# Sums of squares in the projection stage: two full-fp32 products against four rounded ones on squares split in two

## The chip, the cores and the metric

The kernel runs on one core of one Trainium2 chip. The metric is the device time of one execution in microseconds (us); lower is better. A core has a matrix engine (TensorE, PE in the profile, its weight loads PEld), a vector engine (VectorE, DVE), a scalar engine (ScalarE, ACT), GpSimd (POOL), and SyncE (SP), which here issues the DMAs of the stage.

## The reference

One layer of an encoder over 1024 tokens of 1024 features. The part that matters is the input projection and the norms on its results:

```python
h = rms_norm(x, norm_mix_g)
proj = h @ w_in                       # (1024, 6048)
qa, ka, va, cq, ckv, kr, qc, kc, vc, gates = split(proj)
qa = rms_norm(qa.reshape(b, s, 2, A_HEADS, 64), g)    # the same for ka, qc, kc: sums of squares over 64 features
q  = rms_norm(cq, cq_g) @ w_uq
kv = rms_norm(ckv, ckv_g) @ w_ukv     # 256 features in ckv
k  = rms_norm(concat(k_nope, rope(kr)), g)            # over 96 features
```

Three attention branches, a merge and a mixture of 16 experts follow; the change does not touch them.

## The kernel before, in words

The first stage (`project`, up to about 645 us of the span) makes the projection. The activations are kept transposed, features on partitions and tokens along the row. Each fp32 operand is kept as a rounded part (type fp32r, made by ScalarE) and a low part (the value less its rounded part, made by VectorE), and a product is three rounded matmuls: high by high, high by low, low by high.

The stage goes over 30 blocks of 128 features by 1024 tokens, in the order `cq0 cq1 cq2 ckv0 ckv1 qa0 qa1 kr0 qa2 qa3 qr0 ka0 kn0 ka1 qr1 ka2 kn1 qn0 ka3 kn2 qn1 qc0 kn3 qn2 qc1 qn3 qc2 qc3 kc0 vc0`. Most are products of the whole input: 8 steps over 128 input features, each of six 512-column matmuls (L957, L959, L961 for two halves). A `kn` block has 2 such steps and a `qn` or `qr` block 3. A block's result lies in one of three PSUM buffers PB (block number modulo 3). After the blocks come 56 plus 8 rows of matmuls (L1025 to L1027) for the gates and the values.

19 of the blocks (the list `SUMMED`: the qa, ka, qc, kc, ckv and kn blocks) need, for every token, the sum of their squares over the features. For such a block b:

- ScalarE squares PB[b % 3] into `sq[b % 2]` (`square`, L602).
- TensorE multiplies `sq` by a matrix of ones into the single PSUM buffer SS (`after_one`, L973). Two matmul calls of full fp32 stand there, each of which is two passes in the trace, so four records a block. Their semaphore is `sums`. SS must be free of its last reader: of VectorE's `a` (L829) or, after a kn block, of its `v` (L827).
- ScalarE makes the inverse root (`inverse_root`, L646, L648, L654: logarithm, exponential, square). For a kn block it waits for VectorE's copy of the sum first (`v`).
- VectorE corrects it and applies it (`scale`: `a` L829, `r` L832, and `t` L840, which frees PB).
- ScalarE rounds the result (`hi`, L629), VectorE makes its low part (`lo`, L801), and SyncE stores both (`store`, L361 to L370).

Every engine runs its instructions in a written order. In turn n, with b = n - 1, ScalarE does the square of b, the rounding of new weights (`w_hi`), `hi` of block b - 1 and the inverse root of b. VectorE does the low parts of weights (`w_lo`), `lo` of b - 1, and `scale` of b. TensorE puts the sums of block n - 1 inside the product of block n: behind 3 of its 8 steps, or 5 where block n - 1 is a kn, qn or qr block. Where block n itself is a kn, qn or qr block, the sums of n - 1 come behind its whole product (`after_two` for block n - 2 stands just ahead of them: the token sums of a cq, qr or qn block, L1006). So in the sequences ka2 kn1 qn0, ka3 kn2 qn1 and qc0 kn3 qn2, the sums of the ka or qc block and those of the kn block behind it are apart by the 3 steps of the qn product only.

Of the kernel before, what the change touches and what calls it, by code (L numbers as in the profile page):

```python
# [17 lines left out]
F32 = mybir.dt.float32  # L18
F32R = mybir.dt.float32r
I32 = mybir.dt.int32  # L20
U32 = mybir.dt.uint32
ALU = mybir.AluOpType
ACT = mybir.ActivationFunctionType
AX = mybir.AxisListType

P = 128
SEQ = 1024
# [97 lines left out]
def zone(nc, first, last):  # L125

    return Place(nc, ZONE + int(first * KB), ZONE + int(last * KB))
# [12 lines left out]
def project(nc, flags, ident, x, positions, g_mix, w_in, g_a, g_cq, w_uq, g_ckv, w_ukv, g_b, g_c, inv_freq, rq, D, keys_in, small_in):  # L140
# [7 lines left out]
    kinds = [b[0] for b in blocks]  # L148
# [18 lines left out]
    def split_in(n):  # L167

        return [n + 2] if n < 26 else [2 * n - 24, 2 * n - 23] if n < 29 else [34] if n == 29 else []
# [7 lines left out]
    SUMMED = HEADS64 + ("ckv0", "ckv1", "kn")  # L177
# [6 lines left out]
    def nth(group, b):  # L184

        return sum(k in group for k in kinds[0:b + 1])

    splits, squares = [], []
    for n in range(1, NB + 1):
        b, c = n - 1, n - 2  # L190
# [6 lines left out]
    square_no = {b: i + 1 for i, b in enumerate(squares)}  # L197
# [5 lines left out]
    def stage_at(b):  # L203

        return (nth(STAGED, b) - 1) % 2
# [21 lines left out]
    with ExitStack() as st:  # L227
        sb = zone(nc, 0, 56)
        sq = [sb(f"sq{i}", [P, SEQ]) for i in range(2)]
        r0 = sb("r0", [P, SEQ])  # L230
# [9 lines left out]
        sb = zone(nc, 56, 206)  # L240
# [3 lines left out]
        WL = sb("WL", [P, 8, 1024], F32R)  # L244
        raw = [sb(f"w_raw{i}", [P, 1024]) for i in range(3)]
        p_out = [sb(f"p_out{i}", [P, 512]) for i in range(3)]
        ones64 = sb("ones64", [P, P])
        ones128 = sb("ones128", [P, P])
        swap = sb("swap", [P, P])
        ones2 = sb("ones2", [P, 2])  # L250
        ones4 = sb("ones4", [P, 4])
# [3 lines left out]
        eps = sb("eps", [P, 1])  # L255
        quarter_turn = sb("quarter_turn", [P, 1])
        neg_half = sb("neg_half", [P, 64])
        ss = sb("ss", [P, T])
        var = sb("var", [P, T])
        rs = sb("rs", [P, T])  # L260
# [5 lines left out]
        SS = st.enter_context(nc.psum_tensor("SS", [P, 1024], F32))  # L266

        S = {n: flags.enter_context(nc.semaphore("p_" + n)) for n in
             ("x_in0 x_in1 x_in2 x_in3 x_in4 x_in5 x_in6 x_in7 g_in pos_in gains_in raw0 raw1 raw2 consts cols angles quarter tables "
              "ssq var rstd h ht_ps ht_hi ht_lo w_hi w_lo mm row sq ev ln r0 asq hi lo sums perm vturn tok krsum "  # L270
              "krss tokc v a r t rx ru rot vev p_out sent0 sent1 sent2 st0 st1 rk rk_in rt pool_own").split()}
        raw_in = [S[f"raw{i}"] for i in range(3)]
        sent = [S[f"sent{i}"] for i in range(3)]
# [6 lines left out]
        halves = [slice(512 * h, 512 * h + 512) for h in range(2)]  # L280
# [26 lines left out]
        with nc.Block() as block:  # L307
# [144 lines left out]
            def _(pool):  # L452
# [7 lines left out]
                def part(ins):  # L460

                    own.step(ins)
                    own.wait()
# [5 lines left out]
                part(nc.gpsimd.memset(eps[:], EPS))  # L469
                part(nc.gpsimd.memset(quarter_turn[:], TWO_PI / 4))  # L470
                part(nc.gpsimd.memset(ones128[:], 1.0))
                for const in (ones64, ones2, ones4, swap):
                    part(nc.gpsimd.memset(const[:], 0.0))
                for i in range(2):
                    part(nc.gpsimd.memset(ones64[64 * i:64 * i + 64, 64 * i:64 * i + 64], 1.0))
                    part(nc.gpsimd.memset(ones2[64 * i:64 * i + 64, i:i + 1], 1.0))
                for i in range(4):
                    part(nc.gpsimd.memset(ones4[32 * i:32 * i + 32, i:i + 1], 1.0))
# [5 lines left out]
                for h in range(A_HEADS):  # L484
                    i, hh = divmod(h, 2)
                    part(nc.gpsimd.memset(factor[64 * hh:64 * hh + 64, i:i + 1], -A_DIM ** -0.5 / A_SLOPES[h] / 128))
                for h in range(C_HEADS):
                    i, hh = divmod(h, 2)
# [18 lines left out]
                ang, turns, part = sinT[:], krot[:], cosT[:]  # L507
# [30 lines left out]
            def _(act):  # L538
# [40 lines left out]
                def sq_free(b):  # L579

                    if b < 2:
                        return
                    k = kinds[b - 2]
                    if k in SUMMED:
                        act.wait_ge(S["sums"], nth(SUMMED, b - 2))
                    elif k in TOKENS:
                        act.wait_ge(S["tok"], nth(TOKENS, b - 2))
                    elif k == "kr":
                        act.wait_ge(S["krsum"], 1)
                    else:  # L590
                        act.wait_ge(S["vturn"], 1)

                def square(b):
                    k = kinds[b]
                    if k in TURNED:
                        act.wait_ge(S["rot"], nth(TURNED, b))
                        src = krot if k == "kr" else tv
                    else:
                        act.wait_ge(S["mm"], b + 1)
                        sq_free(b)  # L600
                        src = PB[b % 3]
                    nc.scalar.activation(sq[b % 2][:], src[:], ACT.Square).then_inc(S["sq"], 1)  # L602

                def copy(b):
                    act.wait_ge(S["mm"], b + 1)
                    sq_free(b)
                    nc.scalar.activation(sq[b % 2][:], PB[b % 3][:], ACT.Copy).then_inc(S["ev"], 1)
# [92 lines left out]
                for n in range(1, NB + 1):  # L700
                    b = n - 1
# [51 lines left out]
            def _(dve):  # L753
# [11 lines left out]
                def h_lo(t):  # L765
                    at = slice(t * P, (t + 1) * P)
                    for g in range(2):
                        dve.wait_ge(S["ht_hi"], 2 * t + g + 1)
                        nc.vector.tensor_tensor(hT_lo[:, 4 * g:4 * g + 4, at], SS[:, halves[g]].rearrange("p (k w) -> p k w", k=4),
                                                hT_hi[:, 4 * g:4 * g + 4, at].bitcast(F32), ALU.subtract).then_inc(S["ht_lo"], 1)  # L770
# [105 lines left out]
                h_lo(6)  # L876
                normalise(7)
                h_lo(7)
                for n in range(1, NB + 1):
                    b = n - 1  # L880
                    if kinds[b] in ("cq", "qn"):
                        lo(b)
                    for q in split_in(n):
                        w_lo(q)
                    if n >= 2:
                        c = n - 2
                        if kinds[c] == "ckv1":
                            lo(c - 1)
                            lo(c)
                        elif kinds[c] in HEADS64 or kinds[c] in ("kn", "qr"):  # L890
                            lo(c)
                    if kinds[b] in TURNED:
                        turn(b)
                    if kinds[b] in NORMED:
                        scale(b)
                    if kinds[b] == "vc":
                        dve.wait_ge(S["vturn"], 1)
                        dve.wait_ge(st_out[stage_at(b)], 16 * stored(b, False))
                        nc.vector.tensor_copy(st_hi[stage_at(b)][:], SS[:]).then_inc(S["vev"], 1)
# [10 lines left out]
            def _(pe):  # L910
# [22 lines left out]
                def sums_free(b):  # L933

                    earlier = [c for c in range(b) if kinds[c] in HEADS64 + ("ckv1", "kr", "vc", "qr", "kn")]
                    if not earlier:
                        return
                    c = earlier[-1]
                    if kinds[c] == "kn":
                        pe.wait_ge(S["v"], nth(("kn",), c))  # L940
                    elif kinds[c] in TURNED:
                        pe.wait_ge(S["ru"], nth(TURNED, c))
                    elif kinds[c] == "vc":
                        pe.wait_ge(S["vev"], 1)
                    else:
                        pe.wait_ge(S["a"], nth(NORMED, c))
# [18 lines left out]
                def after_one(b):  # L965

                    k = kinds[b]
                    if k in SUMMED:
                        pe.wait_ge(S["sq"], square_no[b])
                        if k != "ckv1":  # L970
                            sums_free(b)
                        for h in range(2):
                            mm = nc.tensor.matmul(SS[:, halves[h]], (ones128 if k in ("ckv0", "ckv1") else ones64)[:], sq[b % 2][:, halves[h]],  # L973
                                                  start=(k != "ckv1"), stop=(k != "ckv0"))
                        mm.then_inc(S["sums"], 1)
                    elif k in TURNED:
                        pe.wait_ge(S["ev"], nth(COPIED, b))
                        sums_free(b)
                        for h in range(2):
                            mm = nc.tensor.matmul(SS[:, halves[h]], swap[:], sq[b % 2][:, halves[h]], start=True, stop=True)  # L980
                        mm.then_inc(S["perm"], 1)
                    elif k == "vc":
                        pe.wait_ge(S["ev"], nth(COPIED, b))
                        sums_free(b)
                        for t in range(T):
                            at = slice(t * P, (t + 1) * P)
                            mm = nc.tensor.transpose(SS[:, at], sq[b % 2][:, at], ident[:])
                        mm.then_inc(S["vturn"], 1)
# [1565 lines left out]
```

## Time and profile before

| what | value |
|---|---|
| time, median of 3 runs | 2162.89 us (2158.89 to 2164.55) |
| the profiled execution: its time | 2162.81 us |
| its span in the trace | 2161.0 us |
| PE busy | 1958.9 us (91%) |
| DVE busy | 1357.2 us (63%) |
| ACT busy | 1089.5 us (50%) |
| mean granted clock of TensorE | 0.954 |

[...] In a row of the timeline the first two numbers are the start and the length in us; "x4" says how many records were merged, and the brackets give the idle time ahead of the row and who ended it. The length of merged matmuls reaches over the start of the next row, because matmuls are pipelined: the distance of two starts is the cost. In a row of the windows each engine's busy time is followed by its count of instructions.

### The profile page before, as it was taken

To read this page: it belongs to the slowest core of one execution; us is meant where nothing else is said; L and a number is where in the kernel's file an instruction comes from. 1 tells how busy PE (TensorE), PEld (TensorE's weight loads), DVE (VectorE), ACT (ScalarE), POOL (GpSimd) and SP (SyncE) were. 2 spreads that over 40 slices of the span, in tenths; PEclk is the share of its full clock that TensorE was granted. 3 is DMA by queue.
4 is the path that set the end of the run, shared out by engine and by line. 5 is a ranking of instruction groups with operands and counts; after the bars stand their busy time and mean duration, and the time that the engine had idled before them with its cause. 6 is when DMAs were issued, how large, how long until landed. Compare 5 with 4: busy or idle time off the path is not lost. (4 is left out here: it accounts for less than half of the span.)

```text
span 2161.0 us, 31719 instructions
## 1 busy us (share of the span) xinstructions
PE 1958.9 (91%) x10106; PEld 1637.8 (76%) x10106; DVE 1357.2 (63%) x2061; ACT 1089.5 (50%) x1542; POOL 161.1 (7%) x158
## 2 busy tenths in 40 slices
PE   7999999999998898899979779998059999999997
PEld 7877777888886777688869668887048888888885
DVE  4346544120003887899965543443989999999994
ACT  4355544221112776566657611110147888888784
POOL 3300002000000000000000000000011211111110
PEclk9999999999998999999999899999579999999998
DMA  4146578343521532101144343331469999999993
GB/s 156 36 110 177 142 191 241 117 137 105 221 72 58 176 92 73 34 32 39 40 148 137 99 155 117 133 119 69 165 226 393 398 395 398 388 399 397 400 395 96
DMA packets 210005, 393.18 MB, mean 182 GB/s; under 512 B 32616, under 2 KB 111720, under 8 KB 209264
## 3 DMA queue, kind: packets, MB, share of 16 engines
q1 hardware_dynamic: 205184, 374.98, 49.1%
q0 software_dynamic: 4752, 17.30, 3.1%
q8 instruction: 40, 0.66, 0.1%
q14 instruction: 29, 0.24, 0.0%
HBM read 317.21 MB, written 75.01 MB: 181 GB/s over the span
## 5 line engine op out<-in xcount | busy, mean ns | idle before, releaser
L2450 DVE TENSOR_TENSOR e_lo<-raw,e_hi 128x1024 fp32r<-128x1024 f32 x384 | 463.5, 1267 | 34.8 <-ACT e_hi L2404 32.9
L2404 ACT ACTIVATE e_hi<-raw 128x1024 fp32r<-128x1024 f32 x384 | 389.2, 1066 | 46.8 <-PE Gps L2342 17.6
L786 DVE TENSOR_TENSOR WL<-w_raw,WH 128x1024 fp32r<-128x1024 f32 (+1 forms) x52 | 61.9, 1193 | 250.1 <-ACT WH L576 250.1
L1025 PE MATMUL PB<-WH,hT_hi 128*128 128x512 f32 x448 | 174.3, 389 | 0.0
L1026 PE MATMUL PB<-WL,hT_hi 128*128 128x512 f32 x448 | 174.3, 389 | 0.0
L1027 PE MATMUL PB<-WH,hT_lo 128*128 128x512 f32 x448 | 174.3, 389 | 0.0
L671 ACT ACTIVATE p_out<-PB 128x512 f32<-128x512 f32 x64 | 38.3, 598 | 248.2 <-PE PB L1027 229.5
L957 PE MATMUL PB<-hT_hi,WH 128*128 128x512 f32 (+1 forms) x368 | 122.7, 394 | 7.0 <-ACT nstat L665 5.0
L1396 PE MATMUL PS<-kb,q 96*128 96x512 f32 x384 | 105.6, 411 | 9.7 <-ACT e L1528 8.5
L959 PE MATMUL PB<-hT_lo,WH 128*128 128x512 f32 (+1 forms) x368 | 113.3, 368 | 0.0
L961 PE MATMUL PB<-hT_hi,WL 128*128 128x512 f32 (+1 forms) x368 | 112.5, 366 | 0.0
L1538 ACT ACTIVATE va<-PTr 128x1024 fp32r<-128x1024 f32 x64 | 65.5, 1024 | 91.2 <-PE PTr L1367 91.2
L1367 PE MATMUL PTr<-ident,e 128*128 128x128 f32 x768 | 101.1, 275 | 3.1 <-DVE va L1704 2.2
L1361 PE MATMUL PS<-ka,q 128*128 128x512 f32 x256 | 76.6, 437 | 23.7 <-DVE small L1613 18.9
L1025 PEld LDWEIGHTS PB<-WH,hT_hi 128*128 128x128 f32 x448 | 84.1, 188 | 17.6
L1026 PEld LDWEIGHTS PB<-WL,hT_hi 128*128 128x128 f32 x448 | 84.1, 188 | 17.4
L1027 PEld LDWEIGHTS PB<-WH,hT_lo 128*128 128x128 f32 x448 | 84.1, 188 | 17.4
L1951 PE MATMUL BR<-mw_hi,oT_hi 128*128 128x512 f32 x192 | 79.4, 414 | 17.7 <-DVE merged L2104 10.6
L957 PEld LDWEIGHTS PB<-hT_hi,WH 128*128 128x128 f32 x368 | 70.8, 195 | 28.8 <-issue 9.5
L1367 PEld LDWEIGHTS PTr<-ident,e 128*128 128x128 f32 x768 | 85.4, 141 | 6.2 <-issue 1.8
L1500 ACT ACTIVATE e<-scores,small 128x1024 f32<-128x1024 f32 x64 | 72.9, 1141 | 26.5 <-DVE small L1616 22.1
L1396 PEld LDWEIGHTS PS<-kb,q 96*128 96x128 f32 x384 | 68.2, 191 | 21.7 <-issue 10.2
(330 smaller groups left out, 4393.4 us busy)
## 6 DMA issues: line engine op xcount, KB each, us to landing
raw<-in_w_exp_gate SPq DMA_DIRECT2D x128, 512.0 KB, 5.5
raw<-in_w_exp_up SPq DMA_DIRECT2D x128, 512.0 KB, 6.8
raw<-in_w_exp_down SPq DMA_DIRECT2D x128, 512.0 KB, 5.9
w_raw<-in_w_in SPq DMA_DIRECT2D x47, 512.0 KB, 4.9
s_sig<-p_out SPq DMA_DIRECT2D x48, 256.0 KB, 2.0
msig<-s_sig SPq DMA_DIRECT2D x48, 256.0 KB, 3.0
q<-s_qa SPq DMA_DIRECT2D x32, 256.0 KB, 4.2
q<-s_qc SPq DMA_DIRECT2D x32, 256.0 KB, 2.7
```

What stands on the lines that cost most here:

```text
L957: nc.tensor.matmul(PB[b % 3][:, cols], WH[:, w, at], high[:, base + k, cols], start=(k == 0), stop=False)
L959: nc.tensor.matmul(PB[b % 3][:, cols], WH[:, w, at], rest[:, base + k, cols], start=False, stop=False)
L961: mm = nc.tensor.matmul(PB[b % 3][:, cols], WL[:, w, at], high[:, base + k, cols], start=False, stop=(k == kk - 1))
L1025: nc.tensor.matmul(bank, top, WH[:, w, cols], start=(k == 0), stop=False)
L1026: nc.tensor.matmul(bank, top, WL[:, w, cols], start=False, stop=False)
L1027: mm = nc.tensor.matmul(bank, low, WH[:, w, cols], start=False, stop=last)
L1361: mm = nc.tensor.matmul(PS[m][:, cols], qa[:, h, m, s, :], ka[:, m * A_HEADS + h, cols], start=(s == 0), stop=(s == 1))
L1367: mm = nc.tensor.transpose(PT[:, b * P:(b + 1) * P], src[:, b * P:(b + 1) * P], ident[:])
L1396: mm = nc.tensor.matmul(PS[h % 2][:, cols], qb[0:B_QK, h, a, :], kb[:, 2 * h + b, cols], start=(i == 0), stop=(i == 2))
L1951: mm = nc.tensor.matmul(BR[h][:], l[b][:, at], r[b * OK + k][:, halves[h]], start=(n == 0), stop=(n == 3 * OK - 1))
L2404: nc.scalar.activation(e_hi[s % SPLIT][:], raw[(KT + SLOTS * j + s) % RAW][:], ACT.Copy).then_inc(S["w_hi"], 1)
L2450: nc.vector.tensor_tensor(e_lo[s % SPLIT][:], raw[at][:], e_hi[s % SPLIT][:].bitcast(F32), ALU.subtract)\
```

## The change

The squares of the 19 blocks are split into a rounded part and a low part, and four rounded matmuls take the place of two full-fp32 ones.

- ScalarE runs the square twice from PSUM: into `sq[b % 2]` as before and then, rounded, into one new buffer `sq_hi`. The second one waits for `sums` and `sq_lo` of the summed block before it, since `sq_hi` is single.
- VectorE subtracts `sq_hi` from `sq` in place (`sq_lo` lies on the same memory as `sq`), as the first instruction of the block's turn, ahead of `w_lo`, `lo` and `scale`.
- TensorE waits for `sq_lo` where it waited for `sq`, and runs ones by `sq_hi` on both halves and ones by `sq_lo` on both halves, accumulated in SS.
- GpSimd fills one more 128x128 matrix of ones at the start.

```diff
@@ project, ScalarE, square(b)
                     nc.scalar.activation(sq[b % 2][:], src[:], ACT.Square).then_inc(S["sq"], 1)
+                    if k in SUMMED:
+                        act.wait_ge(S["sums"], nth(SUMMED, b) - 1)
+                        act.wait_ge(S["sq_lo"], nth(SUMMED, b) - 1)
+                        nc.scalar.activation(sq_hi[:], src[:], ACT.Square).then_inc(S["sq_hi"], 1)
@@ project, VectorE
+                def square_lo(b):
+
+                    dve.wait_ge(S["sq_hi"], nth(SUMMED, b))
+                    nc.vector.tensor_tensor(sq_lo[b % 2][:], sq[b % 2][:], sq_hi[:].bitcast(F32), ALU.subtract).then_inc(S["sq_lo"], 1)
+
                 for n in range(1, NB + 1):
                     b = n - 1
+                    if kinds[b] in SUMMED:
+                        square_lo(b)
                     if kinds[b] in ("cq", "qn"):
                         lo(b)
@@ project, TensorE, after_one(b)
                     if k in SUMMED:
-                        pe.wait_ge(S["sq"], square_no[b])
+                        pe.wait_ge(S["sq_lo"], nth(SUMMED, b))
                         if k != "ckv1":
                             sums_free(b)
+                        one = (ones128r if k in ("ckv0", "ckv1") else ones64)[:]
                         for h in range(2):
-                            mm = nc.tensor.matmul(SS[:, halves[h]], (ones128 if k in ("ckv0", "ckv1") else ones64)[:], sq[b % 2][:, halves[h]],
-                                                  start=(k != "ckv1"), stop=(k != "ckv0"))
+                            nc.tensor.matmul(SS[:, halves[h]], one, sq_hi[:, halves[h]], start=(k != "ckv1"), stop=False)
+                        for h in range(2):
+                            mm = nc.tensor.matmul(SS[:, halves[h]], one, sq_lo[b % 2][:, halves[h]], start=False, stop=(k != "ckv0"))
                         mm.then_inc(S["sums"], 1)
@@ buffers
-        ones64 = sb("ones64", [P, P])
+        ones64 = sb("ones64", [P, P], F32R)
+        ones128r = sb("ones128r", [P, P], F32R)
+        sb2 = zone(nc, 196, 200)
+        sq_hi = sb2("sq_hi", [P, SEQ], F32R)
+        sb2 = zone(nc, 0, 8)
+        sq_lo = [sb2(f"sq_lo{i}", [P, SEQ], F32R) for i in range(2)]
```

## Rows read from the trace of the kernel before

**Rows 1.** The page, busy time of TensorE's matmuls and weight loads, of DVE, ACT and POOL.

```profile
PE 1958.9 (91%) x10106; PEld 1637.8 (76%) x10106; DVE 1357.2 (63%) x2061; ACT 1089.5 (50%) x1542; POOL 161.1 (7%) x158
```

**Rows 2.** A window: length, busy PE, PEld, DVE, ACT, POOL, clock, DMA share, GB/s.

```profile
240.00:280.00 40.00, 37.54 (x164) 27.75 (x163) 22.94 (x25) 22.20 (x29) 0.00 (x0) 1.00 0.65 173
```

**Rows 3.** Groups of instructions by line, from 0 to 700 us.

```profile
L973 PE MATMUL SS<-sq,ones 128*128 128x512 f32 x76 | 38.8, 635 | 2.8 <-DVE av L829 2.1 <-ACT sq L602 0.7
...
L602 ACT ACTIVATE sq<-PB 128x1024 f32<-128x1024 f32 x26 | 26.5, 1019 | 34.7 <-PE PB L961 34.7
L801 DVE TENSOR_TENSOR st_lo<-tv,st_hi 128x1024 f32<-128x1024 f32 x19 | 23.2, 1224 | 13.4 <-ACT st_hi L629 13.3
```

**Rows 4.** Timeline of PE around the sums of ckv0.

```profile
77.75 1.88 PE L973 MATMUL SS<-sq,ones 128*128 128x512 f32 x4
...
79.93 0.63 PE L959 MATMUL PB<-hT_lo,WH 128*128 128x512 f32 x2
80.40 0.62 PE L961 MATMUL PB<-hT_hi,WL 128*128 128x512 f32 x2
```

**Rows 5.** Timeline of PE: sums of ka0, kn0, ka1, ka2, kn1.

```profile
175.80 1.95 PE L1006 MATMUL PB<-ones,sq 128*128 128x4 f32 x16 [0.21 <-ACT sq L602]
177.60 2.73 PE L973 MATMUL SS<-sq,ones 128*128 128x512 f32 x4
...
187.88 1.88 PE L973 MATMUL SS<-sq,ones 128*128 128x512 f32 x4
...
197.81 1.88 PE L973 MATMUL SS<-sq,ones 128*128 128x512 f32 x4
...
217.19 1.96 PE L973 MATMUL SS<-sq,ones 128*128 128x512 f32 x4
...
223.96 1.96 PE L973 MATMUL SS<-sq,ones 128*128 128x512 f32 x4 [0.69 <-DVE av L829]
226.44 0.73 PE L957 MATMUL PB<-hT_hi,WH 128*128 128x512 f32 x2 [0.53 <-DVE tv L840]
```

**Rows 6.** Timeline of ACT: square of the turned qr0; square of kn1.

```profile
174.70 1.04 ACT L602 ACTIVATE sq<-tv 128x1024 f32<-128x1024 f32 x1
...
222.46 1.01 ACT L602 ACTIVATE sq<-PB 128x1024 f32<-128x1024 f32 x1
```

**Rows 7.** Timeline of DVE: last scaling of kn0; first and last of ka2.

```profile
197.10 1.28 DVE L840 SCALAR_TENSOR_TENSOR tv<-PB,col,av 128x1024 f32<-128x1024 f32 x1
...
222.59 1.22 DVE L829 SCALAR_TENSOR_TENSOR av<-SS,av 128x1024 f32<-128x1024 f32 x1 [5.05 <-ACT av L654]
...
225.10 1.28 DVE L840 SCALAR_TENSOR_TENSOR tv<-PB,col,av 128x1024 f32<-128x1024 f32 x1
```

**Rows 8.** Timeline of ACT, waits for DMAs late in the stage.

```profile
308.10 1.03 ACT L629 ACTIVATE st_hi<-PB 128x1024 fp32r<-128x1024 f32 x1 [6.62 <-DMA s_qb<-st_lo]
...
328.37 1.06 ACT L576 ACTIVATE WH<-w_raw 128x1024 fp32r<-128x1024 f32 x1 [13.63 <-DMA w_raw<-in_w_in]
```

**Rows 9.** Timeline of PE: waits late in the stage, and the sums of qc3.

```profile
292.72 1.92 PE L1006 MATMUL PB<-ones,sq 128*128 128x2 f32 x16 [1.52 <-DVE st_lo L801]
...
313.84 1.98 PE L973 MATMUL SS<-sq,ones 128*128 128x512 f32 x4 [0.70 <-ACT sq L602]
...
329.55 1.22 PE L957 MATMUL PB<-hT_hi,WH 128*128 128x512 f32 x2 [5.03 <-ACT nstat L665]
...
336.62 1.88 PE L973 MATMUL SS<-sq,ones 128*128 128x512 f32 x4
```

**Rows 10.** Timeline of DVE: last scaling of qc2.

```profile
335.29 1.28 DVE L840 SCALAR_TENSOR_TENSOR tv<-PB,col,av 128x1024 f32<-128x1024 f32 x1
```

**Rows 11.** Windows of PE: length, PE busy, granted clock, DMA share, GB/s.

```profile
176.00:184.00 8.00, 8.00 (x33) 0.79 0.93 261
223.00:230.00 7.00, 5.78 (x22) 1.00 0.16 30
...
326.00:338.00 12.00, 8.45 (x23) 0.72 0.83 242
```

More of the change, by code:

```diff
@@ L269, in project @@
              ("x_in0 x_in1 x_in2 x_in3 x_in4 x_in5 x_in6 x_in7 g_in pos_in gains_in raw0 raw1 raw2 consts cols angles quarter tables "
-              "ssq var rstd h ht_ps ht_hi ht_lo w_hi w_lo mm row sq ev ln r0 asq hi lo sums perm vturn tok krsum "
+              "ssq var rstd h ht_ps ht_hi ht_lo w_hi w_lo mm row sq sq_hi sq_lo ev ln r0 asq hi lo sums perm vturn tok krsum "
               "krss tokc v a r t rx ru rot vev p_out sent0 sent1 sent2 st0 st1 rk rk_in rt pool_own").split()}
@@ L471, in _ @@
                 part(nc.gpsimd.memset(ones128[:], 1.0))
-                for const in (ones64, ones2, ones4, swap):
-                    part(nc.gpsimd.memset(const[:], 0.0))
+                part(nc.gpsimd.memset(ones128r[:].bitcast(F32), 1.0))
+                for const in (ones64[:].bitcast(F32), ones2[:], ones4[:], swap[:]):
+                    part(nc.gpsimd.memset(const, 0.0))
                 for i in range(2):
-                    part(nc.gpsimd.memset(ones64[64 * i:64 * i + 64, 64 * i:64 * i + 64], 1.0))
+                    part(nc.gpsimd.memset(ones64[64 * i:64 * i + 64, 64 * i:64 * i + 64].bitcast(F32), 1.0))
                     part(nc.gpsimd.memset(ones2[64 * i:64 * i + 64, i:i + 1], 1.0))
```

## The prediction

> **What bounds the kernel now.** I read the page first: TensorE's matmuls are busy for 91% of the span, so a microsecond taken from them is worth a microsecond wherever they really are the last to end [rows 1]. All edits lie in the projection blocks, so only the stretch from 70 to 360 us counts; behind it come rows of matmuls that follow on without a gap, and I pass a shift at 358 us on to the end unchanged. Next, a window of that stretch: from 240 to 280 us PE is busy for 37.5 of 40 us, while VectorE and ScalarE work for 23 and 22 [rows 2]. PE bounds, but small gaps are open. Then the groups by line: the sums L973 are 76 records, which is 19 blocks by four passes, with 38.8 us busy and only 2.8 us of waiting ahead of them; VectorE's `a` ended 2.1 of it [rows 3]. The rest I read from the timelines, where the distance of two starts is the cost.
>
> **Term 1, the products.** Sums begin at 77.75 and the second product group behind them at 79.93, 2.18 us later [rows 4]. One such product group costs 0.46 (79.93 to 80.40), 0.23 for a 512-column rounded matmul, so the four full-fp32 passes cost 2.18 - 0.46 = 1.72 us. Four rounded matmuls should cost 4 x 0.227 = 0.91. Gain: 0.81 us a block, 19 x 0.81 = 15.4 us in all, if nothing waits. No trace shows a rounded matmul with ones as weights; between 0.91 and 1.72 I take 0.91, as all product rows have the same shape and type.
>
> **Term 2, work added.** 19 squares on ScalarE at 1.02 us (the next starts 0.9 later) and 19 subtractions on VectorE at 1.22 us [rows 3], together 19 and 23 us, on engines with 17 us free in those 40. Throughput hides it. The question is order: the sums now wait for square (1.0), rounded square (1.0), subtraction (1.2), 3.5 us with the handovers, where they waited for 1.0. Where the sums stand behind 3 full steps of the next product, PE has 3 x 6 x 0.227 = 4.1 us of cover, just enough. The one more fill on GpSimd is free: its constants are ready long before the first sums.
>
> The subtraction of block b also stands behind everything that VectorE has to do for the block before it, `a`, `r` and `t`, and these hang on that block's own sums. That makes a loop from sums to sums. Its length, from ka2 and kn1: sums start at 217.19 [rows 5], ScalarE is through with the inverse root and reaches the square of kn1 at 222.46 [rows 6], VectorE's `a` starts at 222.59 and `t` ends at 225.10 + 1.28 = 226.38 [rows 7]. The rounded square is then done (222.46 + 0.9 + 1.0), so the subtraction follows `t` and ends at 227.60; PE starts 0.15 after its releaser (`a` ended 223.81, the sums started 223.96), so 227.75. That is 10.56 us behind the sums of ka2, and 9.75 with sums that are 0.81 shorter. Before, PE waited for `a` only.
>
> Against that loop, how soon does PE ask?
>
> - **ka2 and kn1** (likewise ka3 and kn2, qc0 and kn3): 0.91 of sums and 3 product steps of 1.36 are 5.0 us. It waits 4.75 us. From the sums of ka2 to the product of ka3 it took 226.44 - 217.19 = 9.25 [rows 5]; now 9.75 + 0.91 = 10.66. So each such pair loses 1.4 us with both savings counted.
> - **ka0 and kn0**: 5 steps, PE asks at 0.91 + 6.8 = 7.7, waits 2.0, and the distance goes from 187.88 - 177.60 = 10.28 (with a piece at half clock) to 9.75: a gain of 0.5.
> - **kn0 and ka1**: `t` of kn0 ends at 198.38 [rows 7], because a kn block has `v` as well; with the subtraction and handover 199.75, which is 11.87 behind the sums of kn0, 11.06 with shorter sums, against 9.93 before: a loss of 1.1, PE waiting 1.9.
> - **qr0 and qr1**: the token sums waited 0.21 for ScalarE's square of the turned block [rows 5, 6]. ScalarE now runs the rounded square of the ka block ahead of that one, 0.9 more, and PE waits for it: 0.9 lost, twice.
>
> **The sum up to qc0.** Six groups (ckv0 to qa3) give -4.9 us, qr0 takes 0.9: -4.0 at ka0's sums. kn0: -4.5. ka1: -3.4. ka2: -0.8 + 0.9, -3.3. Pair with kn1: -1.9. Pair with kn2: -0.5.
>
> **From 280 to 330 us PE is not the bound.** ScalarE waits 6.62 us for a store of qn2 to leave its buffer, and 13.63 us for a weight load that SyncE issues only behind a store of eight DMAs (qc1) [rows 8]; PE's own waits of 1.52, 0.70 and 5.03 us hang on that chain [rows 9]. It starts at the low part `lo` of qc0, and the change adds no instruction inside it: the blocks whose turns it passes through are qn2 and qn3, which are not summed. In front of `lo` of qc0 the subtraction of kn3 is put: +0.9, less 0.8 for shorter sums, so -0.4 there and at 329.55. No SyncE instruction is added or moved. Later sums of qc1 and qc2 (2 us each, the subtraction behind `lo`) and the third pair's 1.4 are covered by the 5.03 us, of which about 2 are left. Then qc3: `t` of qc2 ends at 336.57 [rows 10], subtraction and handover give 337.94 where PE had 336.62 [rows 9]: +1.3, giving +0.9. The sums of qc3 and kc0 give back 1.6. The balance without the clock is **-0.7 us**: 15.4 won, and all of it spent on waits.
>
> **Term 3, the clock.** [...] The new waits of 4.75 are nearest to the 5.03 one, so I count a fall behind each: for kn1 and kn2 between 1.7 and 3.4, taken as 2.6, together 5.1. Behind kn3 it falls into the covered stretch. The two token waits of 1.1 us are like the row at 175.80: half clock there stretches the sums by 0.9, the rest lies in waits: 1.8. The 2 us waits at kn0 and ka1: 0.8 (one fall of 1.7 at even odds). Around kn3 and qc3: 1.0. Bounds for all: 0, if no wait brings a fall, and 19, if every one brings the dearest (5 x 3.4 + 1.8). I take 8.7, which gives -0.7 + 8.7 = **+8.0 us**.
>
> [...]
>
> **The number.** The profiled execution took 2162.8 us (span 2161.0), within 0.1 of the median of 2162.89. 2162.8 + 8.0 = 2170.8, say 2171.
>
> **The rivals.**
>
> - *The low parts come in time (faster).* If VectorE reached the subtraction before PE asks, every block would keep its 0.81: 2162.8 - 15.4 = 2147. The point from which it decides is the 5.0 us (7.7 at kn0) after which PE asks, against the 9.75 of the loop. For it speaks the cover at the groups outside those sequences, which keep their gain; against it that `a`, `r`, `t` stand ahead of the subtraction in VectorE's order, and nothing in the diff moves them. Chance 0.06.
> - *The waits come but the clock holds (no change).* 2162.8 - 0.7 = 2162. For: the full clock behind the waits at 224 us; against: the fall behind 5.03 us. Chance 0.22.
> - *The clock swings behind every wait (slower still).* About ten waits of 1 us and more, where there were two: -0.7 + 19 = 18, 2181. [...] Chance 0.15.
> - *The rounded products save nothing*, costing 0.43 each as the fp32 passes do: the waits stay about the same and the 15.4 is missing where PE is the bound, 2180 to 2186. Chance 0.03; the product rows speak against it.
> - My own case, 2166 to 2175, has 0.5. What is left, 0.04, I split over no change and faster.
>
> 0.3% is 6.5 us, about what a measurement of this kernel can tell from no change, so the border is at 2169.4. Of my case about 0.37 lies above it. Slower: 0.37 + 0.15 + 0.03 = 0.55. Same: 0.13 + 0.22 + 0.02 = 0.37. Faster: 0.08. The range, 2161 to 2179, takes in the case of a steady clock and part of the swinging one; my own case alone is 2166 to 2175.
>
> **What would show it.** In the trace after: (1) the sums as 76 records with a start-to-start of 0.23 us; (2) waits of PE ahead of the sums of kn1, kn2 and kn3 of 4 to 5 us, and of about 2 at kn0 and ka1, ended by the subtraction; (3) the subtraction starting as `t` of the block before ends; (4) the late wait of 5 us down to 2 to 3.5; (5) half-clock slices behind the long waits, and the first row of the gate matmuls 5 to 10 us later than 357.8. Wrong would be: waits ahead of those sums under 2 us, a clock that stays at full behind them, or a start of the rows earlier than 355.

## The result, and the profile after

The changed kernel takes 2169.91 us (median of 6 runs, 2167.36 to 2173.14) against 2161.19 us (median of 6 runs, 2158.89 to 2164.55): 1.004 times the time before, 95% interval 1.0027 to 1.0053, or 8.7 us more. The profiled execution took 2171.0 us, its span 2169.2.

The page's first part answers to [rows 1]:

```profile
PE 1952.4 (90%) x10106; PEld 1645.8 (76%) x10106; DVE 1378.7 (64%) x2080; ACT 1107.3 (51%) x1561; POOL 164.5 (8%) x159
```

Busy time is the time with an instruction in work. TensorE has 6.5 us less of it and the time is longer, so what was won went into waits. It is 6.5 and not the 15.4 of the cheaper products, as more matmuls ran at half clock, where each costs 0.43 us for 0.23 (shown with the windows below): the mean granted clock from 60 to 375 us is 0.95 where it was 0.98, and half clock takes an estimated 8.0 us more of busy time there (14.5 for 6.5, from windows of 1 us, under term 3 below). VectorE and ScalarE have 19 instructions more each.

The sums of ckv0 in the timeline of PE of the kernel after, beside [rows 4]:

```profile
78.19 0.61 PE L991 MATMUL SS<-sq_hi,ones128r 128*128 128x512 f32 x2
78.64 0.62 PE L993 MATMUL SS<-sq_lo,ones128r 128*128 128x512 f32 x2
79.09 0.62 PE L974 MATMUL PB<-hT_hi,WH 128*128 128x512 f32 x2
```

From 78.19 to 79.09 the four rounded products take 0.90 us, where the four fp32 passes took 1.72.

Who made PE wait in the stage (the waits of the kernel after, 60 to 370 us: us in total, times, longest), beside the brackets in [rows 3, 9]:

```profile
PE SS L991 <- DVE sq_lo L892: 17.9, 6, 4.3
PE PB L974 <- ACT nstat L675: 3.7, 1, 3.7
PE PB L1025 <- ACT sq L608: 2.3, 2, 1.2
```

The sums waited 2.8 us in all before, and wait 17.9 us for the subtraction now. Where these waits lie, in the timeline of PE after, beside [rows 5, 9]:

```profile
172.04 2.70 PE L1025 MATMUL PB<-ones,sq 128*128 128x4 f32 x16 [1.12 <-ACT sq L608]
174.60 1.20 PE L991 MATMUL SS<-sq_hi,ones 128*128 128x512 f32 x2
...
185.06 0.73 PE L991 MATMUL SS<-sq_hi,ones 128*128 128x512 f32 x2
...
196.87 1.20 PE L991 MATMUL SS<-sq_hi,ones 128*128 128x512 f32 x2 [2.42 <-DVE sq_lo L892]
...
216.22 2.53 PE L1025 MATMUL PB<-ones,sq 128*128 128x4 f32 x16 [1.20 <-ACT sq L608]
218.60 1.20 PE L991 MATMUL SS<-sq_hi,ones 128*128 128x512 f32 x2
...
229.07 0.72 PE L991 MATMUL SS<-sq_hi,ones 128*128 128x512 f32 x2 [2.55 <-DVE sq_lo L892]
...
245.43 0.72 PE L991 MATMUL SS<-sq_hi,ones 128*128 128x512 f32 x2
...
255.06 1.22 PE L991 MATMUL SS<-sq_hi,ones 128*128 128x512 f32 x2 [4.34 <-DVE sq_lo L892]
...
272.92 0.72 PE L991 MATMUL SS<-sq_hi,ones 128*128 128x512 f32 x2
...
282.55 1.22 PE L991 MATMUL SS<-sq_hi,ones 128*128 128x512 f32 x2 [4.34 <-DVE sq_lo L892]
...
321.06 0.73 PE L991 MATMUL SS<-sq_hi,ones 128*128 128x512 f32 x2 [3.01 <-DVE sq_lo L892]
...
334.63 1.22 PE L974 MATMUL PB<-hT_hi,WH 128*128 128x512 f32 x2 [3.72 <-ACT nstat L675]
...
342.84 0.74 PE L991 MATMUL SS<-sq_hi,ones 128*128 128x512 f32 x2 [1.20 <-DVE sq_lo L892]
```

The rows of L991 are the sums of ka0, kn0, ka1, ka2, kn1, ka3, kn2, qc0, kn3, qc2 and qc3; the two of L1025 are the token sums, and L974 at 334.63 is a product behind the late wait. The six waits for `sq_lo` make up the 17.9 us; qc1, which is not shown, had none. A pair of rounded matmuls that takes about 1.20 instead of 0.6 to 0.7 ran at half clock: so did five of these groups of sums (174.60, 196.87, 218.60, 255.06, 282.55; the granted clock is 0.50 from 174 to 179, 197 to 200, 218 to 223, 255 to 258 and 283 to 285 us). Against [rows 5] the sums of ka0 come 3.0 us earlier (174.60 for 177.60) and those of ka2 1.4 later (218.60 for 217.19): between the two the saving is gone. What holds the subtraction back stands in the timeline of DVE after, beside [rows 7]:

```profile
224.08 1.23 DVE L839 SCALAR_TENSOR_TENSOR av<-SS,av 128x1024 f32<-128x1024 f32 x1 [5.72 <-ACT av L664]
...
226.60 1.28 DVE L850 SCALAR_TENSOR_TENSOR tv<-PB,col,av 128x1024 f32<-128x1024 f32 x1
227.80 1.21 DVE L892 TENSOR_TENSOR sq_lo<-sq,sq_hi 128x1024 fp32r<-128x1024 f32 x1
```

It follows `t` of ka2 (226.60) without a gap, ends at 229.01, and the sums of kn1 start at 229.07. The clock, in windows of PE after (length, PE busy, granted clock, DMA share, GB/s), beside [rows 11]:

```profile
176.00:184.00 8.00, 8.00 (x29) 0.76 0.70 196
223.00:230.00 7.00, 4.45 (x17) 0.91 0.24 52
250.00:262.00 12.00, 7.66 (x28) 0.86 0.57 153
```

The granted clock is a share of TensorE's full clock. Read in windows of 1 us from 60 to 375 us, it is 1.00 or 0.50 in every trace here, with values between only at the two ends of a stretch at 0.50; such a stretch is what "half clock" means. What it costs, in rounded matmuls of the same trace (timeline of PE; then windows, as above):

```profile
79.09 0.62 PE L974 MATMUL PB<-hT_hi,WH 128*128 128x512 f32 x2
79.55 0.61 PE L976 MATMUL PB<-hT_lo,WH 128*128 128x512 f32 x2
...
176.45 1.05 PE L974 MATMUL PB<-hT_hi,WH 128*128 128x512 f32 x2
177.30 1.05 PE L976 MATMUL PB<-hT_lo,WH 128*128 128x512 f32 x2
```

```profile
78.00:83.00 5.00, 5.00 (x24) 1.00 0.38 108
174.00:179.00 5.00, 5.00 (x14) 0.50 0.96 267
```

Two of them take 0.46 us at 1.00 and 0.85 at 0.50, so one costs 0.23 or 0.43. In the window from 250 to 262, 2 x 0.14 x 12 = 3.4 us ran at half clock, behind a wait of 4.34. The window at 176 stood at 0.79 before, too.

The end of the stage's projection blocks is read at the first matmul of the gates (one line of the code in each trace; the first time in the row is its start). It is not the mark of the prediction: the 357.8 there is the first row of the values, which stand ahead of the gates and take 11.8 us in both traces. That mark is at 362.5 now. "End of the stage" below means the first matmul of the gates; its rows themselves go on to 673.6 us before, and not to about 645 as written further up. After:

```profile
L1044 PE MATMUL PB<-WH,hT_hi x448: 389/389/389, 374.3 to 678.2; 128*128 128x512 f32 x150
```

Before:

```profile
L1025 PE MATMUL PB<-WH,hT_hi x448: 389/389/389, 369.6 to 673.6; 128*128 128x512 f32 x150
```

So of the 8.2 us between the two spans, 4.7 were there at the end of the stage, and 3.5 came behind it, where no instruction differs. Both kernels were traced twice more for that, below.

### The profile page after: what moved, and what is told of

It reads as the page before. It is cut to its first block and busy times, and to the rows that moved or that the text cites. A ratio compares the mean times of both kernels' runs of the same rounds, so it can differ in the third digit from the quotient of the medians.

```text
span 2169.2 us, 31779 instructions
## 1 busy us (share of the span) xinstructions
PE 1952.4 (90%) x10106; PEld 1645.8 (76%) x10106; DVE 1378.7 (64%) x2080; ACT 1107.3 (51%) x1561; POOL 164.5 (8%) x159
## 5 line engine op out<-in xcount | busy, mean ns | idle before, releaser
L974 PE MATMUL PB<-hT_hi,WH 128*128 128x512 f32 (+1 forms) x368 | 117.7, 381 | 4.2 <-ACT nstat L675 3.7
L974 PEld LDWEIGHTS PB<-hT_hi,WH 128*128 128x128 f32 x368 | 72.1, 198 | 18.0 <-ACT nstat L675 4.1
```

Source lines behind the costliest of these rows:

```text
L974: nc.tensor.matmul(PB[b % 3][:, cols], WH[:, w, at], high[:, base + k, cols], start=(k == 0), stop=False)
```

## The experiments

The theory: the subtraction of a block stands in VectorE's order behind `a`, `r` and `t` of the block before; in the sequences with kn blocks PE asks for the sums sooner than that, waits, and loses clock behind the wait. The first rival: the work added costs time wherever it stands. The second: the rounded products do not save what I count.

**Full fp32 for the kn blocks (`e1_kn_full`).**

```diff
+    SPLIT = ("qa", "ka", "qc", "kc", "ckv0", "ckv1")
@@ square, VectorE's loop, after_one
-                    if k in SUMMED:
+                    if k in SPLIT:
```

with the two fp32 products of before for blocks outside `SPLIT`.

> The four kn blocks keep full-fp32 sums of the unsplit squares; the other 15 blocks are split as in the change. Theory (order): the waits ahead of the sums of kn1, kn2 and kn3 fall back to under 1 us, as in the kernel before, one wait of about 2 us stays at ka1 (its subtraction still stands behind the scaling of kn0), the gate rows start 7 to 10 us earlier than in the kernel before (347 to 351 us), and the time is 7 to 10 us under that of before. Rival (the added work itself, wherever it stands): 15 of 19 parts of the loss stay, some 7 us over before.

Measured: 2158.97 us (median of 12, 2154.16 to 2163.74) against 2160.66; ratio 0.9991, interval 0.9982 to 1.0000. The rival is out: it is not slower. The waits at the kn blocks and at ka1 behave as the theory says (timeline of PE of this kernel):

```profile
193.44 0.73 PE L995 MATMUL SS<-sq_hi,ones 128*128 128x512 f32 x2 [1.51 <-DVE sq_lo L895]
...
243.09 1.95 PE L1000 MATMUL SS<-sq,ones64f 128*128 128x512 f32 x4 [0.74 <-DVE av L842]
...
267.21 1.95 PE L1000 MATMUL SS<-sq,ones64f 128*128 128x512 f32 x4 [0.71 <-DVE av L842]
```

kn2 and kn3 wait 0.7 us for `a` again, and ka1 keeps 1.5. But the gain is 1.7 us, not 7 to 10. Part of what is missing stands in waits that I had not counted: the sums of qc1, qc2 and qc3 wait 1.64, 1.48 and 2.22 us for the subtraction. Its profiled run was the fastest of the twelve, and showed the gates at 362.5 us, 7.1 earlier than in the first trace of before (the values at 350.8, inside the 347 to 351). So I traced it again.

> The kernel with full-fp32 sums for the kn blocks once more, for a second trace: the profiled run of the first was the fastest of its 12 runs (2154.2 beside a median of 2159.0). Theory (the clock decides between its runs): this run is slower, with more half-clock stretches, in the stage or in the branches behind it, and the same waits to within 1 us. Rival (the waits differ from run to run): the waits ahead of the sums are longer, at the same clock.

Measured: 2160.44 us. The waits for the subtraction are the same (6.9 us in four, where they were 6.8), but the mean clock from 60 to 375 us fell from 0.98 to 0.97, with the sums of ka0, qc1 and qc3 wholly at half clock where only those of qc1 were, and the sums of ckv0 had begun 1.4 us later (78.09 for 76.72). The gates start at 366.5. The waits for the subtraction do not differ between the runs; the clock and the start do, by 4 us in the stage.

**Only the kn blocks split (`e2_kn_only`)**: the same edit with `SPLIT = ("kn",)`.

> Only the four kn blocks are split; the other 15 keep full-fp32 sums. Theory (order): nearly all waits of the change with almost none of its saving (4 x 0.8 us): waits of 3 to 5 us ahead of the sums of kn1 to kn3, the time 6 to 12 us over before, so at least as slow as the change. Rival (the added work itself): 4 of 19 parts, under 2 us over before.

Measured: 2171.51 us against 2160.66; ratio 1.0048, 1.0034 to 1.0061. Four blocks of nineteen are enough for the whole loss: 10.8 us. Its waits (total, times, longest):

```profile
PE SS L995 <- DVE sq_lo L895: 14.0, 4, 4.3
```

With the first experiment this settles the place: the cost of the change sits in the kn blocks, and it does not follow the amount of work. That it is the order is shown by the same work in another order, further down.

**The waits without the saving (`e3_waits_only`).**

```diff
-    nc.vector.tensor_tensor(sq_lo[b % 2][:], sq[b % 2][:], sq_hi[:].bitcast(F32), ALU.subtract).then_inc(S["sq_lo"], 1)
+    nc.vector.tensor_tensor(sq_hi[:], sq[b % 2][:], sq_hi[:].bitcast(F32), ALU.subtract).then_inc(S["sq_lo"], 1)
@@ after_one: still waits for S["sq_lo"], then
+    mm = nc.tensor.matmul(SS[:, halves[h]], (ones128 if k in ("ckv0", "ckv1") else ones64)[:], sq[b % 2][:, halves[h]], ...)
```

> All squares and subtractions of the change are made and the sums wait for the subtraction, but they are the two full-fp32 products of the unsplit squares, and the subtraction writes into the buffer of the rounded square. Theory: the waits stay and the saving of the products is gone wherever PE is the bound: 8 to 14 us over the change, 17 to 23 over before. Rival (rounded products with ones save nothing): the same time as the change.

Measured: 2185.95 us against 2160.66; ratio 1.0113, 1.0098 to 1.0128, so 25.3 over before and 16.0 over the change (2169.91): above my range of 8 to 14, and about the full 19 x 0.81. I had counted that part of the saving is hidden in waits. That was wrong at the pairs: the loop runs through the sums themselves, and longer sums make each turn of it longer. Its timeline of PE:

```profile
252.87 1.96 PE L988 MATMUL SS<-sq,ones 128*128 128x512 f32 x4
263.27 3.78 PE L988 MATMUL SS<-sq,ones 128*128 128x512 f32 x4 [4.31 <-DVE sq_hi L890]
```

From sums (ka3) to sums (kn2) it takes 10.40 us here and 255.06 - 245.43 = 9.63 in the change. The second group took 3.78 us for 1.96: half clock (0.50 from 263 to 269 us) behind a wait of 4.31.

**The saving without the waits (`e4_gain_only`).**

```diff
+                    dst = sq_lo if k in SUMMED else sq
+                    nc.scalar.activation(dst[b % 2][:], src[:], ACT.Square).then_inc(S["sq"], 1)
@@ no square_lo; after_one
-                        pe.wait_ge(S["sq_lo"], nth(SUMMED, b))
+                        pe.wait_ge(S["sq"], square_no[b])
-                            nc.tensor.matmul(SS[:, halves[h]], one, sq_hi[:, halves[h]], start=(k != "ckv1"), stop=False)
+                            nc.tensor.matmul(SS[:, halves[h]], one, sq_lo[b % 2][:, halves[h]], start=(k != "ckv1"), stop=False)
```

> Leaves out the low part: ScalarE writes the rounded square alone, there is no second square and no subtraction, and four rounded products with ones of 0.5 run on it, as soon as the square is there. Theory: the saving without the waits; the sums cost 0.91 us each, and of 19 x 0.81 = 15.4 us between 10 and 15 reach the end, less where the chain of stores from 280 to 330 us gives the pace: 2146 to 2151 beside 2161. Rival (the products save nothing): no change from before.

Measured: 2150.62 us against 2160.66; ratio 0.9949, 0.9937 to 0.9961. Both the rival of this run and the second of the list above are out: 10 us are there to be had. They are not 15.4, and its waits say where the rest stays (60 to 370 us):

```profile
PE PB L969 <- ACT nstat L672: 5.8, 1, 5.8
PE PB L969 <- DVE tv L847: 5.7, 5, 1.3
```

`t` frees PSUM late (5.7 us in five waits, [rows 5] has 0.53), and the wait behind the chain of stores is 5.8 us, 0.8 longer than the 5.03 of the first trace of before (its other two have 5.6 and 5.7).

**Work for TensorE in the waits (`e5_filled`).**

```diff
@@ TensorE, ahead of the product of a qn, qr or kn block
+                        if kinds[n] == "qn" and n < B_QN3:
+                            product(n, range(3), halves, False)
```

The `False` keeps the added product from signalling that it is done; the few lines for that are left out here.

> The change, with the products of qn0, qn1 and qn2 computed twice (the second time over the first, so the result is the same): TensorE has 4.1 us of work in each of the three waits ahead of the sums of kn1, kn2 and kn3. Theory (the waits are slack of TensorE, and the clock falls behind them): 12 us of matmuls added cost nothing, the waits there fall under 1.5 us, the half clock behind the sums of kn2 and kn3 is gone, and the time is 0 to 4 us under that of the change. Rival (TensorE's work is the bound there): 12 us over the change. Rival (the clock falls for another reason): the same time as the change with the same half-clock stretches.

Measured: 2168.83 us (median of 8) against 2161.34; ratio 1.0031, 1.0020 to 1.0041. 54 matmuls of 0.227 us were added, 12.3 us, and the time did not rise: 1.1 under the change's median, which the intervals do not tell from none. TensorE had that much slack there. The clock in windows of PE (length, PE busy, granted clock, DMA share, GB/s):

```profile
250.00:262.00 12.00, 11.74 (x52) 1.00 0.60 159
276.00:290.00 14.00, 13.74 (x61) 1.00 0.68 182
```

and the second of these in the change:

```profile
276.00:290.00 14.00, 9.66 (x36) 0.88 0.63 170
```

With work in the waits the clock stays at full behind the sums of kn2 and kn3 (1.00 in both windows, where the change has 0.86 and 0.88), so the falls there come from the waits. It is worth little: the gates start at 371.3, where the change's three traces have 371.8 to 376.9 (3.1 under their mean), and the time is 1.1 lower.

**The same work in another order (`e6_kn_early`).**

```diff
@@ ScalarE, turn n (kn_hi lies on the memory of vrow)
+                        if n < NB and kinds[n] == "kn":
+                            square_kn_hi(n)
                         if kinds[c] in TOKENS:
                             token_copy(c)
+                        if n < NB and kinds[n] == "kn":
+                            square(n)
                     if kinds[b] in NORMED:
                         inverse_root(b)
@@ VectorE, turn n
+                    if n < NB and kinds[n] == "kn":
+                        square_lo(n)
                     if kinds[b] in NORMED:
                         scale(b)
@@ VectorE, scale(b), ahead of t
+                    if kinds[b] == "kn" and kinds[b + 1] in SUMMED:
+                        square_lo(b + 1)
```

and `w_hi` behind `square(c)` where block c is a qr block. Where the new lines stand, the calls of the change at their old places are gone (left out here).

> The change with its instructions in another order: both squares of a kn block are made ahead of the inverse root of the block before it (the rounded one in the memory of vrow, free at that time), its subtraction stands ahead of that block's scaling, the subtraction of ka1 stands ahead of the last scaling of kn0, and behind a qr block the weight rounding moves behind the square of the turned block. All 19 blocks are split. Theory (order): the waits ahead of the sums of kn1, kn2, kn3 fall to what the kernel before had (under 1 us), ka1 waits under 1 us, the token sums of qr0 and qr1 under 0.5; the first gate matmul starts 8 to 12 us earlier than in the kernel before (369.6 there), and the time is 6 to 12 us under that of before. Rival (the added work, wherever it stands): within 3 us of the change.

Measured: 2156.57 us (median of 11, 2154.24 to 2159.07) against 2161.34; ratio 0.9974, 0.9965 to 0.9983. That is 4.8 us under before and 13 under the change, with all 19 blocks split. It is the fastest of the kernels that compute the whole layer here. Its timeline of PE:

```profile
192.24 1.22 PE L1012 MATMUL SS<-sq_hi,ones 128*128 128x512 f32 x2 [2.59 <-DVE sq_lo L849]
...
243.39 0.70 PE L1012 MATMUL SS<-kn_hi,ones 128*128 128x512 f32 x2 [0.92 <-DVE av L861]
...
268.94 0.70 PE L1012 MATMUL SS<-kn_hi,ones 128*128 128x512 f32 x2 [0.72 <-DVE av L861]
...
324.02 0.73 PE L995 MATMUL PB<-hT_hi,WH 128*128 128x512 f32 x2 [3.61 <-ACT nstat L683]
```

kn1 does not wait, kn2 and kn3 wait under 1 us, for `a`, as before the change, and the token sums wait 0.26. So the order is the cause: the same work costs 13 us less in another one. Several places were moved at once, and what each is worth was not measured alone. The expectation missed in three points: the gain is 4.8 and not 6 to 12, the gates start at 363.7, 6.0 earlier than in the first trace of before and not 8 to 12, and ka1 still waits 2.59. VectorE's timeline has the reason for the last:

```profile
181.33 1.22 DVE L812 TENSOR_TENSOR WL<-w_raw,WH 128x1024 fp32r<-128x1024 f32 x1
182.61 1.23 DVE L827 TENSOR_TENSOR st_lo<-tv,st_hi 128x1024 f32<-128x1024 f32 x1
183.75 1.22 DVE L859 TENSOR_TENSOR vrow<-SS,krss 128x1024 f32<-128x1024 f32 x1
```

The sums of kn0 now start at 180.42, so early that `v` (183.75) waits for two older instructions of VectorE. One place in VectorE's order was mended, and the next one became the bound.

**Both kernels again (`a2_change_again`, `a3_change_again`, `b2_before_again`, `b3_before_again`)**, to see where the 3.5 us behind the stage come from.

> The change once more, for a second trace. In the first one the stage ended 4.7 us later than before and the end came 8.2 later. If the 3.5 us outside the stage come from where the half-clock stretches happen to fall in the attention branches, they differ in this trace by some us; if they belong to the change, they come again as 3 to 4 us with the same stretches. In the stage the waits ahead of the sums of ka1, kn1, kn2, kn3 come again, 2 to 5 us each, and the stage ends 3 to 9 us later than before.

> The kernel before once more, for a second trace. From the first gate matmul to the end it took 1791.4 us in its first trace; the change took 1794.9 and 1797.9. If that part is a matter of where the half-clock stretches fall, it moves by several us here with no edit made (1789 to 1798); if the change makes it longer, it stays at 1791.4 within 1 us.

> The same, for a third trace: as for the second. The stage should end within 1.5 us of the first trace's 369.6, as no wait in it depends on the clock beyond the three half-clock stretches seen.

> The change for a third trace: the first gate matmul 2 to 5 us later than in the kernel before, and the part behind it between 1790 and 1798 us; the mean over the three traces of each kernel then tells how much of the 8.7 us lies in the stage.

| trace | first gate matmul | from there to the end of the span | mean clock, 60 to 375 us |
|---|---|---|---|
| before, first | 369.6 | 1791.4 | 0.98 |
| before, second | 368.2 | 1790.1 | 0.98 |
| before, third | 369.8 | 1794.9 | 0.98 |
| change, first | 374.3 | 1794.9 | 0.95 |
| change, second | 371.8 | 1797.9 | 0.95 |
| change, third | 376.9 | 1793.5 | 0.94 |

Two expectations missed: the second trace of the change ends the stage 2.2 us later than the first of before (3 to 9 expected), and the third 7.3 (2 to 5 expected). In the third, qc3 waits 3.85 us for the subtraction where the first had 1.20.

In the means the stage ends 374.3 - 369.2 = 5.1 us later, and the part behind it takes 1795.4 - 1792.1 = 3.3 us more. That part moves by 4.8 us between traces of the same kernel before, and the ranges overlap. So it varies with no edit made; whether the 3.3 us are chance or belong to the change stays open. What speaks for more than chance is that in all three traces of the change the last 30 us ahead of the second branch ran at a mean clock of 0.94, and at 1.00 in the first two of before; but in the third of before they ran at 0.94 as well.

## Why the prediction was right, and where it was not

The time was forecast as 2171 and is 2169.9; the difference as +8.0 and is +8.7. The stage was put 2.9 us too long and the part behind it 3.3 too short, so part of that nearness is luck. By its steps:

- **Term 1** was right: 0.90 us measured for 0.91 forecast, and the ckv and qa blocks kept it: from the sums of ckv1 to those of qa3 a group came 0.8 to 0.9 us earlier each time.
- **Term 2, the loop**, was right in its length at the pairs: ka3 to kn2 and qc0 to kn3 both take 9.63 us, forecast 9.75, and PE waits 4.34 (4.75 forecast). The token sums wait 1.12 and 1.20 (1.1). It missed at kn0, where no wait came for the 2.0 forecast, and at kn1, 2.55 for 4.75: ahead of both the clock was already at half (0.50 from 174 to 179 and from 218 to 223 us), so that PE asked later. The half clock and the wait take each other's place there. In the second trace of the change the sums of ka0 ran at full clock and kn0 follows 9.61 us behind them, near the 9.75, and again without a wait, as part of the product between them ran at half (0.50 from 174 to 177 us). The experiments on the kn blocks and on the order show that this loop is the cause.
- **kn0 and ka1** was sized too small: 196.87 - 185.06 = 11.81 us where the working has 11.06, and PE waits 2.42 for 1.9. The 0.81 of the shorter sums was taken off, but they do not bring `v` of kn0 forward: it started 2.01 us behind the start of the sums before (189.89 for 187.88) and starts 2.14 behind it now (187.20 for 185.06), as it stands behind `w_lo` and `lo` in VectorE's order. The reordered kernel ran into the same bound.
- **The late chain**: 2 us of the 5.03 were to be left and 3.72 are, above the 2 to 3.5 named as a sign. Of the sums that were to wait 2 us under its cover, qc1 waited not at all and qc2 3.01; qc3 waited 1.20 (1.3). The chain gave back about 1 us between qc0 (6.3 us later than before) and the wait at 334.63 (5.1 later).
- **The balance of waits** is where the stage was oversized. I had put the stage at +8.0; its end comes 5.1 us later in the mean of three traces, so the first row of values too, for which 5 to 10 was named. The balance of -0.7 is 15.4 won, 16.4 of new waits, and 1.7 given back at kn0, where the 10.28 of before held a piece at half clock. From the sums of ckv0 to the first row of values PE's waits are 11.8, 13.0 and 12.3 us in the three traces of before and 24.4, 23.3 and 25.8 in those of the change: 12.1 more, 4.3 under the forecast. The misses at kn0 and kn1 (2.0 and 2.2 in the first trace) are about as much.
- **Term 3, the clock**, was right in kind (mean clock from 0.98 to 0.95). Over windows of 1 us, the busy time of PE times what the granted clock lacks to 1.00 adds up to 6.5, 3.5 and 6.2 us before and 14.5, 14.3 and 16.9 after: an estimate of 9.8 more. The sum had 8.7, or 7.0 with the piece at kn0 taken off, so the term was not too large. Its parts are estimates. The 1.7 and the 3.4 behind the 2.6 that each fall is taken as are half of two stretches at half clock in the trace of before, 3.4 us (0.79 over 8 us) and 6.7 us (0.72 over 12 us) [rows 11]. No run shows the 2.6 itself: by the same estimate from windows of 1 us, the half clock at the sums of kn2 cost 1.7, 1.6 and 2.3 us in the three traces of the change, and that at the sums of kn1 nothing in the first two and 3.1 in the third. The error is that the sum adds waits and half clock as if each cost its full size, and the half clock ahead of kn0 and kn1 used up waits that were counted too. -15.4 + 12.1 + 9.8 makes +6.5 where the stage measures +5.1; where the 1.4 between them lies is open. With the waits of the pairs filled, the full clock came back behind kn2 and kn3 and the time fell by about 1 us.
- **"I pass a shift at 358 us on to the end unchanged"** is the step that failed outright. 3.3 us more arose behind the stage in the means, and whether they belong to the change is open. The two misses, 2.9 too much in the stage and 3.3 too little behind it, cancelled. So it is luck that the total is nearer than the working deserves.

The rival of the full saving (2147) had the size of the prize about right, 2150.6 without the second square and the subtraction. Its condition was not met. The rival of a clock that swings behind every wait (2181) is borne out in part. Of the nine waits of 1.1 to 4.3 us in the first trace of the change, six have half clock behind them: those of 1.12 and 1.20 ahead of the token sums, of 2.42 ahead of ka1, of 4.34 ahead of kn2 and kn3, and of 3.72 at 334.63. Behind kn2 and kn3 it goes when the waits are filled. But the waits of 0.5 and 0.7 us around 224 us brought none [rows 11], those of 2.55 ahead of kn1, 3.01 ahead of qc2 and 1.20 ahead of qc3 brought none either, and the time did not reach the 2181.

## What to carry to other kernels

Cheaper work on the bounding engine is worth what the new operand's path leaves of it: before splitting an operand, find for each use how soon the consumer asks and what stands ahead of the new instruction in its engine's order, and begin with the tightest pair. Here the four kn blocks alone lost 10.8 us and the other fifteen alone won 1.7; the same work in another order, their squares and subtraction ahead of the older block's work among it, turned +8.7 into -4.8 us. A difference of a few us in one trace should be split at the end of the edited stage and traced again, since the rest of the program moved by 4.8 us here with no edit.

## What the runs showed of the hardware

- Four passes of full fp32, 512 columns each, cost 1.72 us and four rounded matmuls of 512 columns 0.90, so a pass costs 0.43 and a rounded matmul 0.23 at full clock (1.00 from 78 to 83 us in both traces). At 0.50 a rounded matmul costs 0.43 (176.45 to 177.30 for two).
- Token sums of 16 narrow matmuls behind waits of 1.12 and 1.20 us ran into half clock (172.04, 216.22; 0.57 from 172 to 180 us, 0.62 from 216 to 225), while the same 16 behind 0.26 us in the reordered kernel were not followed by it at 170.65 (1.00 from 172 to 180) and were at 210.49 (0.50 from 213 to 215): the same sequence falls or does not, and one trace does not decide it.
- Half clock ahead of a wait shortened the wait: PE waited 4.34 us at kn2, where the product ahead ran at full clock (1.00 from 245 to 254 us), and 2.55 at kn1 (first trace of the change), where it had run in part at half (0.50 from 218 to 224).
- The kernel before spread over 2157.6 to 2166.5 us in all its runs here, and the one without the second square and subtraction over 2150.1 to 2150.8.
